# Sums of squares with tokens on partitions, and a row spread over partitions by products with the identity

## The chip, the cores and the metric

The kernel runs on one core of a Trainium2 chip. The metric is the device time of one execution in microseconds (us), and a kernel's time is the median of its runs. The engines that matter here are TensorE (PE; its weight loads have rows of their own, PEld), VectorE (DVE), ScalarE (ACT), and the queue that issues most loads, SyncE (SP). They run beside each other and wait for one another by semaphores. All data is float32. A float32 product stands in the trace as two matmul instructions, each with its own weight load, so 8 products are x16.

## What is computed

Two transformer blocks on 512 tokens of width 1024. What matters for the change are four RMS norms, over the whole width of each token:

```python
def rms_norm(x, g):
    xf = x.astype(jnp.float32)
    y = xf * lax.rsqrt(jnp.mean(jnp.square(xf), axis=-1, keepdims=True) + NORM_EPS)
    return (y * g.astype(jnp.float32)).astype(x.dtype)

# block 1
h = rms_norm(x, norm1_g[l]) * (1.0 + scale1) + shift1       # stage 0, then h @ w_in
h2 = rms_norm(x, norm2_g[l]) * (1.0 + scale2) + shift2      # stage 1, then router and 32 experts
# block 2
h = rmsnorm(x, norm1_g[l])                                  # stage 2, then h @ w_in
h = rmsnorm(x, norm2_g[l])                                  # stage 3, then h @ w_ffn_in
```

Between them lie a recurrence, two kinds of attention, a mixture of experts (all 32 experts' weights are streamed in) and a feed-forward part.

## The kernel before

The activations are held transposed: `xT` and `hT` are eight tiles of 128 features by 512 tokens. A norm needs one number for each token, that is, a row of 512 values that lies in all 128 partitions, since features are on partitions.

Each of the four stages goes the same way. ScalarE squares the eight tiles of `xT` (`square`, L811; in stage 2 L1023). TensorE multiplies each squared tile with a matrix of ones, 128x128, as the weights and the 512 tokens as the moving side (`sum_square`, L2066; stage 2 L2530), and adds the eight products in one PSUM bank: every partition then holds the same row of 512 sums. `root` (L816) takes the square root of all 128x512 values on ScalarE. VectorE takes the reciprocal of all 128x512 (L1317 in stage 0, L1590 in stage 1, L1263 in stages 2 and 3) and multiplies the eight tiles of `xT` by it (`scale_tiles` L1270 in stages 0 and 1, with ScalarE's `scale_shift` L821 behind it; `norm_plain` L1265 in stages 2 and 3). TensorE's next products wait for those tiles.

The order on each engine is written out by hand. These places matter:

- **Stage 0.** SyncE loads four chunks of `ada_w`. VectorE works through them one after the other, `ada(0)` to `ada(3)`: one instruction of L1302, six of L1304 and one of L1307 each. TensorE follows with `sum_mod(n)` (L2073): 4 products with a single moving column. The accumulators `acc` are two, so `ada(n)` from n = 2 waits for `mod_mm` to reach n - 1, which `sum_mod(n - 2)` gives. In TensorE's order all eight `sum_square(0, k)` stand ahead of `sum_mod(0)`.
- **Stage 1.** The output projection (`mixed_out`, L2391) makes eight tiles; VectorE adds each to `xT` (L1583), ScalarE squares it, and `sum_square(1, m - 2)` stands between the products of tile m and of tile m + 1. The last two sums follow. Behind the norm come the router's 32 products with 32 moving columns (L2425), transposes (L2049), a write of the rows to memory and their gather for the experts.
- **Stage 2.** The end of the experts' loop. The last products into eight banks (L2524) end together, VectorE adds them to `xT` (L1760), ScalarE squares, and the eight sums (L2530) stand by themselves. ScalarE waits for the last sum before it loads the table for the root.
- **Stage 3.** As stage 1, behind `w_o`: sums stand between the products of its tiles, 16 instructions each, and the table for the root is loaded ahead of the wait.

Of the kernel before, what the change touches and what calls it, by code (L numbers as in the profile page):

```python
# [7 lines left out]
ALU = mybir.AluOpType  # L8
# [7 lines left out]
P = 128  # L16
# [204 lines left out]
def program(nc, a, out):  # L221
# [38 lines left out]
    with ExitStack() as ctx:  # L260
# [27 lines left out]
        def A(i, n=1):  # L288
            return arena[:, i * T:(i + n) * T]
# [66 lines left out]
        up_wa, up_g = A(26), A(27)  # L356
        acc = [A(28), A(29)]
        rstd = A(30)
        KR = R(16, 8).rearrange("p (c j t) -> p c j t", c=4, j=2)
        ktT = R(24, 4).rearrange("p (c t) -> p c t", c=4)  # L360
        btT = R(28, 4).rearrange("p (c t) -> p c t", c=4)
# [433 lines left out]
        def _(act):  # L795
# [16 lines left out]

            def root(stage):
                if stage != 2:
                    act.wait_ge(ss_done, (1, 2, None, 3)[stage])
                act.activation(rstd, bank[SS_BANK[stage]][:, :], ACT.Sqrt, scale=1.0 / D, bias=eps(0)).then_inc(rs_ready, 1)  # L816

            def scale_shift(stage, shift):
                for k in range(KD):
# [344 lines left out]
        def _(dve):  # L1164
# [84 lines left out]
            def sum_w(m):  # L1249
# [8 lines left out]
                dve.wait_ge(sums_ready, 4 * m + 3)  # L1258
                dve.tensor_tensor(w_sum(m, 3), w_part(m, 1, 0), w_sum(m, 1), ALU.subtract).then_inc(sums_ready, 1)

            def norm_plain(stage, name):
                dve.wait_ge(rs_ready, stage + 1)
                link(dve.reciprocal(rstd, rstd))  # L1263
                for k in range(KD):
                    dve.scalar_tensor_tensor(out=hT[:, k, :], in0=xT[:, k, :], scalar=col(name, k), in1=rstd,  # L1265
                                             op0=ALU.mult, op1=ALU.mult).then_inc(h_ready, 1)

            def scale_tiles():
                for k in range(KD):
                    dve.tensor_tensor(hT[:, k, :], xT[:, k, :], rstd, ALU.mult).then_inc(scaled_ready, 1)  # L1270

            dve.wait_ge(tables_in, 32)
            dve.wait_ge(up_in, 64)
# [39 lines left out]

            for n in range(4):
                ada(n)
            dve.wait_ge(rs_ready, 1)
            link(dve.reciprocal(rstd, rstd))  # L1317
            modulation(0, 16, 4)
            dve.scalar_tensor_tensor(out=gain[:, :], in0=mod[:, 8:16], scalar=1.0, in1=vec[:, VEC_AT["norm1_g"]:VEC_AT["norm1_g"] + KD],
                                     op0=ALU.add, op1=ALU.mult).then_inc(scaled_ready, 1)  # L1320
            scale_tiles()
            def shift(m):

                b = plan.bank(("z", m))
# [255 lines left out]
            for m in range(KD):  # L1580
# [5 lines left out]

            dve.scalar_tensor_tensor(out=gain[:, :], in0=mod[:, 32:40], scalar=1.0, in1=vec[:, VEC_AT["norm2_g"]:VEC_AT["norm2_g"] + KD],
                                     op0=ALU.add, op1=ALU.mult).then_inc(scaled_ready, 1)
            dve.wait_ge(rs_ready, 2)
            link(dve.reciprocal(rstd, rstd))  # L1590
            scale_tiles()
            for t in range(NT):
                b = plan.bank(("lg", t))
                dve.wait_ge(filled, plan.at["lg", t] + 1)
# [446 lines left out]
        def _(pe):  # L2041
# [21 lines left out]

            def sum_square(stage, k):
                pe.wait_ge(sq_ready, (0, 1, None, 2)[stage] * KD + k + 1)
                ins = mm(bank[SS_BANK[stage]][:, :], ones, hT[:, k, :], start=(k == 0), stop=(k == KD - 1))  # L2066
                if k == KD - 1:
                    ins.then_inc(ss_done, 1)

            def sum_mod(n):  # L2070
                pe.wait_ge(ada_used, n + 1)
# [6 lines left out]
                sum_square(0, k)  # L2078
            for n in range(4):
                sum_mod(n)  # L2080
            def loaded(name):

                s = slot_of["win", name]
                pe.wait_ge(slot_in[s], 16 * load_of["win", name])
# [330 lines left out]

            for k in range(KD - 2, KD):
                sum_square(1, k)
            pe.wait_ge(moe_in, 16)
            for t in range(NT):
                b = plan.bank(("lg", t))  # L2420
# [78 lines left out]
            with pe.Fori(0, passes) as j:  # L2499
# [27 lines left out]
                            ins.then_inc(mix_mm, 1)  # L2527
                for k in range(KD):
                    pe.wait_ge(sq2_ready, j * KD + (k + 1))
                    ins = mm(bank[SS_BANK[2]][:, :], ones, square2[:, k, :], start=(k == 0), stop=(k == KD - 1))  # L2530
                ins.then_inc(mix_mm, 1)

            pe.wait_ge(x2_ready, 1)
            loaded2(pe, "q2")
            w = slot2("q2", KD, 512)
            for t in range(NT):
# [207 lines left out]
                    sum_square(3, m - 2)  # L2744
            for k in range(KD - 2, KD):
                sum_square(3, k)
            def half_product(m, n):

                key = ("gu", m, n)
                b = plan.bank(key)  # L2750
                pe.wait_ge(evac[b], plan.turn(key))
                left, right, summed = {
                    1: (w_part(m, 0, 0), h_part(0, 0), 0), 2: (w_part(m, 1, 0), h_part(1, 0), 0),
                    3: (w_sum(m, 3), h_part(1, 1), 4), 4: (w_part(m, 1, 1), h_sum(3), 0),
                    5: (w_sum(m, 0), h_sum(0), 1), 6: (w_sum(m, 1), h_sum(1), 3), 7: (w_sum(m, 2), h_sum(2), 2)}[n]
                if n == 1:
                    loaded2(pe, ("fi", m // 2))
                    pe.wait_ge(h_ready, 3 * KD + 4)
                elif n == 2:
                    pe.wait_ge(h_ready, 4 * KD)  # L2760
                elif n == 4:
                    pe.wait_ge(h_ready, 4 * KD + 4)
                else:
                    pe.wait_ge(h_ready, 4 * KD + {3: 0, 5: 1, 6: 3, 7: 2}[n])
                    pe.wait_ge(sums_ready, 4 * m + summed)
                for k in range(4):
                    ins = mm(bank[b][:, 0:HALF], left[:, k, :], right[:, k, :], start=(k == 0 and n in (1, 2, 5)), stop=(k == 3),  # L2767
                             skip_group_check=True)
                ins.then_inc(filled, 1)
# [68 lines left out]
```

## Time and profile before

| | us |
|---|---|
| median of 3 runs | 2682.32 (2679.11 to 2686.48) |
| the profiled execution | 2676.38 |
| its span | 2674.7 |
| TensorE busy | 2543.1 (95%) |
| VectorE busy | 964.0 (36%) |
| ScalarE busy | 432.5 (16%) |

A busy engine is one with an instruction of its own under way. The clock that TensorE was granted stands in the page and in its stretches as a share of full speed: 1.00 is 2.4 GHz and 0.50 is 1.2 GHz; a value between them says which part of the stretch each held. Idle time of an engine that isn't the bottleneck costs nothing, so the chain of waits has to be read beside the busy times.

### The profile page before, as it was taken

What the parts mean: (1) busy time and instruction counts of PE and PEld (TensorE: products, weight loads), DVE (VectorE), ACT (ScalarE), POOL (GpSimd) and SP (SyncE); (2) the same over time, 40 slices, a digit from 0 to 9 for tenths busy, and PEclk for the clock granted to TensorE, in tenths of its full rate; (3) what the DMA queues carried; (4) which work ended last, traced back from release to release, by engine and by line L of the source; (5) the groups of instructions that cost most, each with busy time, mean ns of one, the idle gap of its engine ahead of it and who ended that gap; (6) DMA issues with size and microseconds to landing.
All of it is one profiled execution on the core that took longest, in us unless ns stands there. A gap on an engine that the chain in (4) does not pass through costs nothing.

```text
span 2674.7 us, 49323 instructions
## 1 busy us (share of the span) xinstructions
PE 2543.1 (95%) x20809; PEld 1426.8 (53%) x20809; DVE 964.0 (36%) x1840; ACT 432.5 (16%) x864; POOL 129.7 (5%) x188
## 2 busy tenths in 40 slices
PE   5999999797999999999999999799999998999999
PEld 2444787644344444444444444435556644888888
DVE  5563655413222222222222222424145322555451
ACT  2411143412001010000000000011124301111100
POOL 0000000000000000010000010300000000000000
PEclk8999999897999999999999999799999999999999
DMA  7432000106999999999999999661110101121221
GB/s 270 154 126 95 3 2 1 65 1 270 370 410 410 408 409 407 408 410 409 407 406 408 409 409 408 238 217 63 53 74 32 32 32 63 63 95 63 87 65 53
DMA packets 142654, 555.42 MB, mean 208 GB/s; under 512 B 14672, under 2 KB 50544, under 8 KB 93152
## 3 DMA queue, kind: packets, MB, share of 16 engines
q1 hardware_dynamic: 127088, 515.22, 49.3%
q0 software_dynamic: 12896, 36.48, 4.1%
q10 hardware_dynamic: 2576, 2.36, 0.3%
q8 instruction: 71, 1.16, 0.2%
q14 instruction: 23, 0.19, 0.0%
HBM read 537.25 MB, written 16.78 MB: 207 GB/s over the span
## 4 chain that ended last, share of the span: by engine, by line
PE 91%; DVE 4%; ACT 2%; DMA 1%; issue 1%; POOL 0%; SPq 0%; ACTq 0%; POOLq 0%; DVEq 0%
PE psum L2477 25%; PE psum L2061 20%; PE psum L2494 13%; PE psum L2767 10%; PE psum L2796 5%; PE psum L2219 2%; PE psum L2391 2%; PE psum L2686 2%; PE psum L2663 1%; PE psum L2464 1%; PE psum L2333 1%; PE psum L2359 1%; PE psum L2641 1%; PE psum L2651 1%; DVE arena L1304 1%
## 5 line engine op out<-in xcount | busy, mean ns | idle before, releaser
L2477 PE MATMUL psum<-ring,arena 128*32 128x512 f32 x6144 | 668.0, 594 | 3.6 <-ACT arena L1005 3.6
L2477 PEld LDWEIGHTS psum<-ring,arena 128*32 128x32 f32 x6144 | 196.7, 110 | 446.4 <-issue 446.0
L2494 PE MATMUL psum<-ring,arena 128*32 128x256 f32 x6144 | 339.8, 381 | 2.1 <-DVE arena L1696 2.1
L2061 PE MATMUL psum<-hT,ring 128*128 128x512 f32 x752 | 337.3, 605 | 3.3 <-ACT hT L821 3.3
L2494 PEld LDWEIGHTS psum<-ring,arena 128*32 128x32 f32 x6144 | 197.4, 110 | 132.8 <-issue 3.6
L2061 PEld LDWEIGHTS psum<-hT,ring 128*128 128x128 f32 x752 | 143.6, 194 | 179.9 <-issue 177.9
L1680 DVE TENSOR_TENSOR arena<-psum,hT 128x768 f32<-128x768 f32 x32 | 30.6, 957 | 536.1 <-PE psum L2477 536.1
L1011 ACT ACTIVATE arena<-arena 128x768 f32<-128x768 f32 x32 | 27.1, 846 | 844.3 <-DVE arena L1682 844.3
L2767 PE MATMUL psum<-ring 128*128 128x256 f32 x704 | 159.1, 379 | 0.5 <-ACT arena L807 0.5
L2767 PEld LDWEIGHTS psum<-ring 128*128 128x128 f32 x704 | 133.7, 190 | 19.1 <-ACT arena L807 0.9
L2767 PE MATMUL psum<-hT,ring 128*128 128x256 f32 x528 | 122.6, 383 | 7.9 <-DVE hT L1265 7.1
L807 ACT ACTIVATE arena<-psum 128x256 f32<-128x256 f32 (+1 forms) x119 | 55.8, 478 | 423.0 <-PE psum L2061 296.3
L2767 PEld LDWEIGHTS psum<-hT,ring 128*128 128x128 f32 x528 | 101.2, 192 | 23.0 <-issue 7.9
L2796 PE MATMUL psum<-arena,ring 128*128 128x256 f32 x488 | 107.1, 379 | 0.6 <-DVE xT L2013 0.6
L1702 DVE COPY arena<-psum 128x768 f32<-128x768 f32 x32 | 30.6, 958 | 210.9 <-PE psum L2494 210.9
L2061 PE MATMUL psum<-ring,hT 128*128 128x512 f32 (+1 forms) x256 | 98.1, 544 | 6.5 <-DVE hT L1265 6.5
L2796 PEld LDWEIGHTS psum<-arena,ring 128*128 128x128 f32 x488 | 92.6, 190 | 13.5 <-DVE xT L2013 1.0
L753 POOL DMA_INDIRECT arena<-h_rows,small x34 | 34.7, 1022 | 1317.1 <-issue 671.6
L2061 PE MATMUL psum<-arena,ring 128*128 128x512 f32 x192 | 84.6, 593 | 1.8 <-DVE arena L1944 1.8
L762 POOL DMA_DIRECT2D expert_rows<-arena x128 | 71.2, 557 | 279.1 <-issue 266.8
L2061 PEld LDWEIGHTS psum<-ring,hT 128*128 128x128 f32 x256 | 47.1, 208 | 55.7 <-issue 54.1
L1214 DVE TENSOR_TENSOR arena<-arena,psum 128x256 f32<-128x256 f32 x66 | 27.6, 419 | 115.9 <-PE psum L2767 91.3
(390 smaller groups left out, 2592.9 us busy)
## 6 DMA issues: line engine op xcount, KB each, us to landing
ring<-in_exp_w SPq DMA_DIRECT2D x384, 1024.0 KB, 15.6
ring<-in_w_in SPq DMA_DIRECT2D x15, 2048.0 KB, 8.1
ring<-in_ada_w SPq DMA_DIRECT2D x12, 2048.0 KB, 8.1
ring<-in_w_ffn_in SPq DMA_DIRECT2D x22, 1024.0 KB, 7.7
expert_rows<-arena POOLq DMA_DIRECT2D x128, 96.0 KB, 6.0
ring<-in_w_ffn_out SPq DMA_DIRECT2D x8, 1408.0 KB, 6.8
ring<-in_w_out SPq DMA_DIRECT2D x2, 2048.0 KB, 7.9
ring<-in_w_o SPq DMA_DIRECT2D x2, 2048.0 KB, 8.0
```

The lines of the kernel that those rows point to most:

```text
L753: pool.indirect_dma_start(XR, None, h2_d, bass.IndirectOffsetOnAxis(ap=slot_token[0:CAP, 0:1], axis=0)).then_inc(rows_in, 16)
L762: pool.dma_start(dst, Y[q * SG:(q + 1) * SG]).then_inc(y_out, 16)
L807: act.activation(args[0], bank[plan.bank(key)][:, :] if len(args) < 3 else args[2], args[1], **kw)\
L1680: dve.tensor_tensor(G, *half(0), ALU.add).then_inc(moe_chain, 1)
L2061: ins = mm(dst, l, r, start=(i == 0), stop=(i == len(parts) - 1))
L2219: ins = mm(dst[ps, h * HD:(h + 1) * HD], left[ps, h, :], right[ps, h, :], start=True, stop=True)
L2391: ins = mm(bank[b][:, :], wo_slot(k // 4)[:, k % 4, m * P:(m + 1) * P], mixT(k), start=(k == 0), stop=(k == KD - 1))
L2477: ins = mm(bank[s][q * SG:(q + 1) * SG, :], XG[:, k, s * SG:(s + 1) * SG], w[:, q], start=(k == 0), stop=(k == KD - 1))
L2494: ins = mm(bank[3 + s // 2][q * SG:(q + 1) * SG, (s % 2) * 256:(s % 2 + 1) * 256], aT2k[:, s, k // 2, k % 2, :], w2_slot(k)[:, q * 256:(q ...
L2686: ins = mm(bank[b][:, :], l, r, start=(i == 0), stop=(i == len(parts) - 1))
L2767: ins = mm(bank[b][:, 0:HALF], left[:, k, :], right[:, k, :], start=(k == 0 and n in (1, 2, 5)), stop=(k == 3), skip_group_check=True)
L2796: ins = mm(bank[b][:, 0:HALF], left, right, start=(k == 0 and n in (1, 2, 5)), stop=(k == HK - 1), skip_group_check=True)
```

## The change

The squared tile becomes the weights and one column of ones the moving side. A product then gives 128 sums, one for each token of the tile's quarter, on 128 partitions; four quarters make a 128x4 tile of sums (`SS_BANK`, columns 0 to 3). So each sum is 4 products with one moving column where it was 1 with 512. The root and the reciprocal work on these 128x4 values (`rms`). A new step on TensorE, `spread_rms`, then multiplies each column, broadcast over 128 columns as the weights, with the identity, which puts the row of 512 values on all partitions in PSUM bank 4 (`rstd_rows`); VectorE's multiplications read it there. The chain gains two hand-overs: VectorE to TensorE (`rs_ready`, an even value), and TensorE to VectorE (`ss_done`, `ROWS`).

```diff
+        rms = rstd[:, 0:NT]
+        rstd_rows = bank[4][:, :]
+        ROOT, ROWS = (1, 3, None, 6), (2, 4, 5, 7)
...
-                    act.wait_ge(ss_done, (1, 2, None, 3)[stage])
-                act.activation(rstd, bank[SS_BANK[stage]][:, :], ACT.Sqrt, scale=1.0 / D, bias=eps(0)).then_inc(rs_ready, 1)
+                    act.wait_ge(ss_done, ROOT[stage])
+                act.activation(rms, bank[SS_BANK[stage]][:, 0:NT], ACT.Sqrt, scale=1.0 / D, bias=eps(0)).then_inc(rs_ready, 1)
...
+            def turn_over(stage):
+                dve.wait_ge(rs_ready, 2 * stage + 1)
+                dve.reciprocal(rms, rms).then_inc(rs_ready, 1)
+
             def norm_plain(stage, name):
-                dve.wait_ge(rs_ready, stage + 1)
-                link(dve.reciprocal(rstd, rstd))
+                turn_over(stage)
+                dve.wait_ge(ss_done, ROWS[stage])
                 for k in range(KD):
-                    dve.scalar_tensor_tensor(out=hT[:, k, :], in0=xT[:, k, :], scalar=col(name, k), in1=rstd,
+                    dve.scalar_tensor_tensor(out=hT[:, k, :], in0=xT[:, k, :], scalar=col(name, k), in1=rstd_rows,
...
-            def scale_tiles():
+            def scale_tiles(stage):
+                dve.wait_ge(ss_done, ROWS[stage])
                 for k in range(KD):
-                    dve.tensor_tensor(hT[:, k, :], xT[:, k, :], rstd, ALU.mult).then_inc(scaled_ready, 1)
+                    dve.tensor_tensor(hT[:, k, :], xT[:, k, :], rstd_rows, ALU.mult).then_inc(scaled_ready, 1)
...
             for n in range(4):
                 ada(n)
-            dve.wait_ge(rs_ready, 1)
-            link(dve.reciprocal(rstd, rstd))
+            turn_over(0)
             modulation(0, 16, 4)
...
-                ins = mm(bank[SS_BANK[stage]][:, :], ones, hT[:, k, :], start=(k == 0), stop=(k == KD - 1))
+                for t in range(NT):
+                    ins = mm(bank[SS_BANK[stage]][:, t:t + 1], hT[:, k, t * P:(t + 1) * P], ones[:, 0:1],
+                             start=(k == 0 and t == 0), stop=(k == KD - 1), skip_group_check=True)
                 if k == KD - 1:
                     ins.then_inc(ss_done, 1)
+
+            def spread_rms(stage):
+                pe.wait_ge(rs_ready, 2 * stage + 2)
+                for t in range(NT):
+                    ins = mm(bank[4][:, t * P:(t + 1) * P], rms[:, t:t + 1].to_broadcast([P, P]), ident, start=True, stop=True)
+                ins.then_inc(ss_done, 1)
...
             for n in range(4):
                 sum_mod(n)
+            spread_rms(0)
...
             for k in range(KD - 2, KD):
                 sum_square(1, k)
+            spread_rms(1)
```

In stage 2 the sums (L2530) change in the same way and `spread_rms(2)` stands behind the wait for `x2_ready`; in stage 3 `spread_rms(3)` stands behind the last sum.

The start of TensorE's order, before. L2066 is a sum of squares, L2073 is `sum_mod`, L2061 the first product with `w_in`:

```order
L2066 MATMUL psum<-hT,cst 128x512 [waits sq_ready,tables_in]
L2066 MATMUL psum<-hT,cst 128x512 [waits sq_ready] x7
L2073 MATMUL psum<-cst,arena 128x1 [waits ada_used]
L2073 MATMUL psum<-cst,arena 128x1 x3
...
L2061 MATMUL psum<-hT,ring 128x512 [waits h_ready,slot_in0]
```

The same place now, where L2073 is a sum of squares, L2087 is `sum_mod` and L2081 is `spread_rms`:

```order
L2073 MATMUL psum<-cst,hT 128x1 [waits sq_ready,tables_in]
L2073 MATMUL psum<-cst,hT 128x1 x3
L2073 MATMUL psum<-cst,hT 128x1 [waits sq_ready]
...
L2087 MATMUL psum<-cst,arena 128x1 [waits ada_used]
L2087 MATMUL psum<-cst,arena 128x1 x3
L2081 MATMUL psum<-cst,arena 128x128 [waits rs_ready]
L2081 MATMUL psum<-cst,arena 128x128 x3
L2067 MATMUL psum<-hT,ring 128x512 [waits h_ready,slot_in0]
```

The eight wide products have become 32 with one column, all ahead of `sum_mod(0)`, and four products stand between the last `sum_mod` and the projection.

VectorE in stage 0, before, from `ada(2)` on:

```order
L1302 TENSOR_SCALAR arena<-ring,small 128x512 [waits mod_mm,slot_in4]
L1304 SCALAR_TENSOR_TENSOR arena<-ring,small,arena 128x512 [waits dve_chain] x6
L1307 SCALAR_TENSOR_TENSOR arena<-ring,small,arena 128x512 [waits dve_chain]
...
L1317 RECIPROCAL arena<-arena 128x512 [waits rs_ready]
L1312 TENSOR_TENSOR mod<-psum,vec 128x16 [waits mod_mm,dve_chain]
L1319 SCALAR_TENSOR_TENSOR gain<-mod,vec 128x8 [waits dve_chain]
L1270 TENSOR_TENSOR hT<-xT,arena 128x512 x8
```

And now:

```order
L1310 TENSOR_SCALAR arena<-ring,small 128x512 [waits mod_mm,slot_in4]
L1312 SCALAR_TENSOR_TENSOR arena<-ring,small,arena 128x512 [waits dve_chain] x6
L1315 SCALAR_TENSOR_TENSOR arena<-ring,small,arena 128x512 [waits dve_chain]
...
L1266 RECIPROCAL arena<-arena 128x4 [waits rs_ready]
L1320 TENSOR_TENSOR mod<-psum,vec 128x16 [waits mod_mm]
L1326 SCALAR_TENSOR_TENSOR gain<-mod,vec 128x8 [waits dve_chain]
L1278 TENSOR_TENSOR hT<-xT,psum 128x512 [waits ss_done]
L1278 TENSOR_TENSOR hT<-xT,psum 128x512 x7
```

The order is the same; the reciprocal is short, and the first multiplication has a wait for TensorE in front. The wait of `ada(2)` for `mod_mm` stood there before.

## Rows read from the trace of the kernel before

**Rows 1.** The page: the chain that ended last, by engine.
```profile
PE 91%; DVE 4%; ACT 2%; DMA 1%; issue 1%; POOL 0%; SPq 0%; ACTq 0%; POOLq 0%; DVEq 0%
```

**Rows 2.** Timeline of stage 1: start, length, engine, line, instructions [idle before].
```profile
608.12 2.79 PE L2066 MATMUL psum<-hT,cst 128*128 128x512 f32 x6
...
609.10 0.63 ACT L811 ACTIVATE hT<-xT 128x512 f32<-128x512 f32 x1 [3.66 <-DVE xT L1583]
...
610.95 0.69 ACT L816 ACTIVATE arena<-psum,cst 128x512 f32<-128x512 f32 x1 [1.22 <-PE psum L2066]
611.67 3.35 DVE L1590 RECIPROCAL arena<-arena 128x512 f32<-128x512 f32 x1 [2.53 <-ACT arena L816]
...
616.74 13.84 PE L2425 MATMUL psum<-arena,hT 128*128 128x32 f32 x64 [5.83 <-ACT hT L821]
...
635.22 2.36 PE L2061 MATMUL psum<-arena,cst 128*128 128x32 f32 x20
```

**Rows 3.** Timeline of stage 2: sums, table, first multiplication.
```profile
1737.86 7.13 PE L2530 MATMUL psum<-arena,cst 128*128 128x512 f32 x16
...
1745.16 1.28 ACT L816 ACT_TABLE_LOAD   x1 [2.75 <-PE psum L2530]
...
1750.57 5.39 DVE L1265 SCALAR_TENSOR_TENSOR hT<-xT,vec,arena 128x512 f32<-128x512 f32 x8
```

**Rows 4.** Timeline of stage 3: last sums, table, first multiplication.
```profile
2258.61 2.74 PE L2066 MATMUL psum<-hT,cst 128*128 128x512 f32 x6
...
2260.18 1.28 ACT L816 ACT_TABLE_LOAD   x1
...
2265.59 5.39 DVE L1265 SCALAR_TENSOR_TENSOR hT<-xT,vec,arena 128x512 f32<-128x512 f32 x8
```

**Rows 5.** Timeline of TensorE from the program's start.
```profile
20.27 9.71 PE L2066 MATMUL psum<-hT,cst 128*128 128x512 f32 x16 [20.27 <-ACT hT L811]
...
31.32 1.05 PE L2073 MATMUL psum<-cst,arena 128*128 128x1 f32 x8 [0.56 <-DVE arena L1307]
...
43.14 1.87 PE L2073 MATMUL psum<-cst,arena 128*128 128x1 f32 x8 [4.04 <-DVE arena L1307]
```

**Rows 6.** Stretch of stage 0: from-to, busy time of each engine, granted clock, DMA.
```profile
30.00:40.00 10.00, 3.68 (x23) 3.42 (x23) 9.57 (x15) 0.69 (x1) 0.00 (x0) 0.62 1.07 376
```

**Rows 7.** Timeline of VectorE in stage 0: `ada(2)`, and the multiplications.
```profile
31.18 0.48 DVE L1302 TENSOR_SCALAR arena<-ring,small 128x512 f32<-128x512 f32 x1
...
46.67 3.69 DVE L1270 TENSOR_TENSOR hT<-xT,arena 128x512 f32<-128x512 f32 x6
```

**Rows 8.** Source lines L990 and L1615: duration min/median/max, ns.
```profile
L990 ACT ACTIVATE arena<-arena x1: 215/215/215, 638.1 to 638.1; 128x16 f32<-128x16 f32 x1
...
L1615 DVE RECIPROCAL arena<-arena x1: 178/178/178, 638.6 to 638.6; 128x4 f32<-128x4 f32 x1
```

**Rows 9.** Timeline of stage 2: products with 128 moving columns, at either clock.
```profile
1731.24 3.78 PE L2524 MATMUL psum<-cst,arena 128*128 128x128 f32 x16 [1.21 <-DVE arena L1755]
...
1735.86 2.05 PE L2524 MATMUL psum<-cst,arena 128*128 128x128 f32 x16 [0.84 <-DVE arena L1755]
```

**Rows 10.** Stretches of stage 1, behind the last sum and in the router.
```profile
614.00:617.00 3.00, 0.26 (x2) 0.29 (x2) 2.97 (x5) 1.22 (x2) 0.00 (x0) 0.84 1.02 431
...
624.00:628.00 4.00, 4.00 (x20) 4.00 (x21) 0.00 (x0) 0.00 (x0) 0.00 (x0) 0.50 1.01 422
```

**Rows 11.** Stretches of stage 2, at the sums' start and behind their end.
```profile
1735.00:1738.00 3.00, 2.15 (x18) 2.00 (x18) 2.42 (x4) 0.80 (x2) 0.00 (x0) 0.90 0.99 365
...
1748.00:1751.00 3.00, 0.00 (x0) 0.00 (x0) 2.96 (x2) 0.00 (x0) 0.54 (x2) 0.71 1.07 255
```

**Rows 12.** Stretches: behind groups of single-column products; then in one of 128x24 products.
```profile
111.00:115.00 4.00, 4.00 (x11) 1.82 (x10) 3.82 (x6) 0.00 (x0) 0.00 (x0) 1.00 0.00 0
...
158.60:162.00 3.40, 3.40 (x5) 1.34 (x5) 3.33 (x7) 0.00 (x0) 0.00 (x0) 0.51 0.99 375
...
1829.00:1831.00 2.00, 2.00 (x12) 2.00 (x11) 1.90 (x7) 0.00 (x0) 0.00 (x0) 0.50 0.00 0
```

More of the change, by code:

```diff
@@ L1320, in _ @@
                                      op0=ALU.add, op1=ALU.mult).then_inc(scaled_ready, 1)
-            scale_tiles()
+            scale_tiles(0)
             def shift(m):
@@ L1588, in _ @@
                                      op0=ALU.add, op1=ALU.mult).then_inc(scaled_ready, 1)
-            dve.wait_ge(rs_ready, 2)
-            link(dve.reciprocal(rstd, rstd))
-            scale_tiles()
+            turn_over(1)
+            scale_tiles(1)
             for t in range(NT):
@@ L2529, in _ @@
                     pe.wait_ge(sq2_ready, j * KD + (k + 1))
-                    ins = mm(bank[SS_BANK[2]][:, :], ones, square2[:, k, :], start=(k == 0), stop=(k == KD - 1))
+                    for t in range(NT):
+                        ins = mm(bank[SS_BANK[2]][:, t:t + 1], square2[:, k, t * P:(t + 1) * P], ones[:, 0:1],
+                                 start=(k == 0 and t == 0), stop=(k == KD - 1), skip_group_check=True)
                 ins.then_inc(mix_mm, 1)
             pe.wait_ge(x2_ready, 1)
+            spread_rms(2)
             loaded2(pe, "q2")
@@ L2746, in _ @@
                 sum_square(3, k)
+            spread_rms(3)
             def half_product(m, n):
```

## The prediction, on record before the changed kernel ran

> **What bounds the kernel now.** I read the page first: of the chain that ended last, 91% is TensorE and only 4% VectorE and 2% ScalarE [rows 1]. So an edit that shortens work on VectorE and ScalarE can gain only where TensorE stands still for it. Then I read the timeline of each norm, and then the granted clock around it, because TensorE's rest and its kind of work both change there.
>
> In stage 1 the last sums of squares end at 610.91, the root takes 0.69 on 128x512, the reciprocal 3.35, and the router's first product starts at 616.74 after 5.83 of idle time [rows 2]. In stage 2 the sums end at 1744.99 (1737.86 + 7.13), a table load of 1.28 follows, and the first multiplication starts at 1750.57, 5.58 behind the sums [rows 3]. In stage 3 the sums end at 2261.35, but the root is held by the table load until 2261.46, and the first multiplication starts at 2265.59 [rows 4]. In these three the root and the reciprocal, about 4.1 together, lie wholly on the path.
>
> Stage 0 is different. VectorE makes the `ada` accumulators there without a pause: `ada(2)` starts at 31.18 and `ada(3)` ends at 43.1, when the last `sum_mod` group can start (43.14) [rows 5, 7]. The reciprocal stands behind that and the multiplications start at 46.67 [rows 7].
>
> **Prices.** At the full clock 20 small products took 2.36 [rows 2] and 8 single-column ones 1.05 [rows 5]: each further one costs (2.36 - 1.05) / 12 = 0.109, and a group has a tail of about 0.18. At half clock 64 with 32 columns took 13.84 [rows 2] and 8 with one column 1.87 [rows 5]: each costs (13.84 - 1.87) / 56 = 0.214, with a tail of 0.16. These products are bound by their weight loads, since the number of columns makes no difference. The wide instructions cost 7.13 / 16 = 0.45 [rows 3]. A tile's sum is now 8 instructions, 8 x 0.109 = 0.87, against 2 x 0.45 = 0.90 before; at half clock 8 x 0.214 = 1.71, twice as much, as for the wide ones. So at a given clock the new sums cost what the old ones cost, and the whole question is the clock.
>
> `spread_rms` is 8 instructions of 128 moving columns. Sixteen such took 2.05 at nearly full clock and 3.78 at half [rows 9]: 8 take 1.05 or 2.05 with the tail. The small root is priced by 128x16, 0.22, and the small reciprocal by 128x4, 0.18 [rows 8]. Each hand-over costs some 0.04. VectorE's read from PSUM I cost at nothing: the trace has no multiplication of this form apart, but the kernel's scale-and-add of `xT` from PSUM runs at the same pace as its likes; the bound is 0.1 per tile, and only the first tile counts.
>
> **Which clock.** Two things are seen. Single-column products did not hold the clock up: in stage 0 the last wide product ends at 29.98, groups of single-column ones follow, and the clock of the stretch 30 to 40 averages 0.62, which is full speed until 32.4 and half from there [rows 5, 6]. And narrow products did not raise it: through the 64 router products, without a gap between them, it stayed at 0.50 (1.2 GHz) [rows 10], and in a run of 128x24 products it fell to 0.50 [rows 12]. Behind wide work the clock fell at 616.0 (5.1 after the end) in stage 1 [rows 10] and at 1749.3 (4.3 after) in stage 2 [rows 11]. So it falls 2.4 to 5.1 after the last wide work; I take 4.0.
>
> **Stage 0: 4.8 slower.** The 16 wide instructions took 9.71 [rows 5] where 16 took 7.13 in stage 2; the 2.6 between them is six instructions at half clock, after which the clock came up. Now nothing wide comes. The 64 single-column instructions take 64 x 0.214 + 0.16 = 13.9, from 20.27 to 34.1. All of `sum_mod(0)` is queued behind them on TensorE and ends 1.7 later, at 35.8. `ada(2)` waits for it and starts at 35.9 and not at 31.18: 4.7 late. The wait was there before, met at 30.8, just in time. Then `ada(3)` ends at 47.8, the reciprocal is done at 48.0, `sum_mod(3)` and the spread are 16 instructions, 16 x 0.214 + 0.16 = 3.6, to 51.4, and the multiplications start at 51.5, against 46.67. What the short reciprocal saves here is eaten by that last pair of groups, which the long one used to cover. Behind it the path is TensorE's projection, so the 4.8 passes through. Bounds: 4.3 to 5.3.
>
> A rule of the Trainium skill speaks against this term. "TensorE: Matmul & The Clock Gate", section "LDWEIGHTS (loading the stationary operand)", gives a weight load as its columns divided by 1.2 in ns, 107 ns for 128, with no dependence on the clock. By it the 64 would take 6.8, `ada(2)` would not be held, and stage 0 would be 1.4 faster; the whole change would come to about 9 us faster, with 2.8 in stage 2 and 2.5 in stages 1 and 3 each. The trace disagrees: the same kind of product takes 0.109 in one place and 0.214 in the other [rows 2, 5], so I give that way no more than its part in the first rival.
>
> **Stage 1: 1.8 faster.** The last square is ready at 609.73 [rows 2], its 8 instructions end near 610.85, where the old ones ended. Then root 0.22, reciprocal 0.18, spread 1.05 or 2.05 and the hand-overs: the first multiplication starts at 612.5 to 613.5 against 611.67 + 3.35 = 615.02. That is 2.5 or 1.5 faster; with the last wide product now at 608.1 the clock falls around the spread, so 2.0. I take 0.2 off for twelve changes between wide and single-column products in stages 1 and 3, and the same in stage 3. The router still starts at half clock, so its 13.84 stays.
>
> **Stage 2: 1.3 slower.** The clock had come up just before the sums (0.90 over 1735 to 1738) [rows 11]. Now the last wide work ends where the sums start, at 1737.86. With 4.0 at full clock 37 instructions are done, 27 remain at 0.214, and the end is 1747.8, which is 2.8 late; by a fall after 5.1 or 2.4 it is 1.8 or 4.4, and 6.7 if the clock is low from the start. Behind the sums: 0.17 to the table, 1.28, root 0.22, reciprocal 0.18, spread 2.05 at half clock, hand-overs 0.13: 4.03 against 5.58, or 1.55 faster. Net 1.3 slower, bounds 0.2 and 5.2.
>
> **Stage 3: 1.8 faster.** The root starts at 2261.46 as before, held by the table, and the first multiplication starts 0.22 + 0.18 + 1.05 or 2.05 + 0.13 later, at 2263.05 to 2264.05 against 2265.59: 2.5 or 1.5, middle 2.0, less the 0.2.
>
> **Sum.** 4.8 - 1.8 + 1.3 - 1.8 = 2.5 slower. The profiled execution took 2676.38, so 2678.9 on its own scale; the median of the runs shown, 2682.32, lies 5.9 above it, so I predict 2684.8. The bounds of the terms (4.3 to 5.3, -2.4 to -1.2, 0.2 to 5.2, -2.4 to -1.2) add up to -0.3 and +8.1, so this case alone gives 2682 to 2690.5.
>
> **Rivals.**
> First, the clock is not lost: it comes up under single-column products as it did under wide ones, and stays. Then stage 0's sums end where they ended (24 instructions at half clock and 40 at full, 9.7), `ada(2)` isn't held, and the start of the multiplications is 43.14 + 3.6, 0.1 late. Stages 1, 2 and 3 gain 2.5 each: 7.4 faster, 2674.9. The page on TensorE in the Trainium skill (section "What's actually happening") says that the chip sets the clock by how busy TensorE has been; if any product counts as busy, this is the outcome. Against it stand the router's products at 0.50 [rows 10]. Chance 0.09.
>
> Second, beyond that, the shorter rest lets the clock survive into what follows: the router's 64 at 64 x 0.109 + 0.18 = 7.2 and not 13.84, 6.6 faster, and at most 2.6 in stage 2 and in stage 3, what the recovery cost in stage 0. With the first rival 19 faster, 2663. For it: in stage 1 TensorE's rest shrinks from 5.8 to about 3.3 with a spread in it. Against: the clock already falls under narrow products. Chance 0.04.
>
> Third, clearly slower: in stages 1 and 3 the groups of eight single-column instructions between the wide ones pull the clock down in the middle of dense work. Such a fall was seen once right behind such a group: 0.51 over 3.4 us of wide products [rows 12], which costs half, 1.7. There are twelve groups; from four falls on this adds 6.8 or more and gives 2691.6. Against it: behind another group the clock held at 1.00 [rows 12], and 8 wide instructions, some 3.6 us, stand between two groups in stage 1, and 16 in stage 3. Chance 0.10.
>
> **How the numbers follow.** The forecast has 0.77. A measurement of this kernel can tell 0.3%, or 8 us, from no change. All of the forecast but 0.02 at its top lies within that, and so does most of the first rival. Faster: 0.04 of the second rival and 0.03 of the first. Slower: 0.08 of the third and 0.02 of the forecast. The rest, 0.83, is no change that can be told. The range leaves out the second rival and the third beyond 2692, and reaches down to the first: 2675 to 2692.
>
> **What would show it.** In the profile after: 64 single-column products in about 13.9 at the start and a wait of VectorE before `ada(2)` of near 4.7 would prove the first term; the start of the multiplications at 51.5 its size. In stage 1 the first multiplication 1.6 to 2.6 behind the sums' end, where it was 4.1. In stage 2 sums of more than 8 us with a clock that falls during them. Wrong would be: a clock that rises during the sums of stage 0 (first rival), router products in less than 10 us (second), or stretches at 0.50 between 586 and 608 or 2210 and 2258 (third).

## The result, and the profile after

The changed kernel takes 2687.56 us (median of 22 runs, 2683.10 to 2689.46), the kernel before 2681.29 on the same chip (median of 22, 2676.43 to 2686.62). The ratio is 1.0022, with an interval of 1.0016 to 1.0028: 6.3 us slower, 4.3 to 7.5 by the interval. The forecast was 2.5 slower at 2684.8, and a range of 2675 to 2692. The direction was right, and so were the largest term and its cause; the size was off by 3.8, most of it in stage 1.

The page first: the chain that ended last, and the busy time of the engines.

```profile
PE 2560.8 (95%) x21033; PEld 1464.0 (54%) x21033; DVE 952.0 (35%) x1840; ACT 430.6 (16%) x864; POOL 129.0 (5%) x188
...
PE 93%; DVE 2%; ACT 2%; DMA 1%; issue 1%; POOL 1%; SPq 0%; ACTq 0%; POOLq 0%; DVEq 0%
```

VectorE's share of the chain fell from 4% to 2% [rows 1] and its busy time from 964.0 to 952.0. Both are what the change aims at. TensorE's busy time rose by 17.7, from 2543.1. The work was moved from an engine with slack to the one without. Not all of the 17.7 is the change's: the profiled execution before was one of the quicker ones (4.9 below its median), the one after an ordinary one (2688.33, 0.8 above its median).

To find the places, I took the distance between two instructions that both kernels have, around each norm, in both traces. Each term is "after" less "before", in us:

| place | before | after | term |
|---|---|---|---|
| stage 0: first sum to first projection | 28.08 | 33.06 | +4.98 |
| stage 1: first sum to the experts' first product | 69.40 | 70.00 | +0.60 |
| stage 2: first sum to first projection | 13.61 | 15.46 | +1.85 |
| stage 3: first sum to first feed-forward product | 48.48 | 47.18 | -1.30 |
| sum | | | +6.13 |

The sum agrees with the difference of the medians, 6.3. Each term is from one execution, though, and in other kernels with the same code in a stage a term moved by up to 0.9 (the last table of the experiments). The two profiled spans differ by 12.0 (2674.7 and 2686.7). The other 5.9 lie in code that is the same in both, and 5.1 of them between the first projection and stage 1's first sum: 538.31 before and 543.43 after. That is chance and not a late effect of the new stage 0. In the traces of five more kernels with the old stage 0 this stretch took 537.8 to 543.5, and in three more with the one-column form 538.2 to 540.7. Within it stretches at half clock fall differently from one execution to the next: over the 300 us from the same point of the program on, the granted clock was 0.95 in one and 0.94 in the other, over the next 80 it was 0.81 and 0.78. These are the stretches of before (200 on) and of after (205 on):

```profile
200.00:500.00 300.00, 275.88 (x3315) 211.00 (x3314) 155.13 (x299) 82.13 (x165) 0.00 (x0) 0.95 0.09 29
500.00:580.00 80.00, 68.92 (x229) 41.41 (x230) 19.33 (x44) 25.50 (x63) 0.00 (x0) 0.81 0.08 28
```
```profile
205.00:505.00 300.00, 276.95 (x3301) 210.77 (x3300) 153.94 (x296) 80.65 (x163) 0.00 (x0) 0.94 0.08 29
505.00:585.00 80.00, 67.06 (x234) 42.21 (x234) 20.61 (x46) 26.93 (x64) 0.00 (x0) 0.78 0.09 29
```

**Stage 0.** TensorE's timeline after, which answers to [rows 5], and then VectorE's, which answers to [rows 7]:

```profile
20.25 13.78 PE L2073 MATMUL psum<-cst,hT 128*128 128x1 f32 x64 [20.25 <-ACT hT L814]
33.89 3.55 PE L2087 MATMUL psum<-cst,arena 128*128 128x1 f32 x16
...
47.81 1.87 PE L2087 MATMUL psum<-cst,arena 128*128 128x1 f32 x8 [4.04 <-DVE arena L1315]
49.54 2.05 PE L2081 MATMUL psum<-cst,arena 128*128 128x128 f32 x8
53.31 7.24 PE L2067 MATMUL psum<-hT,ring 128*128 128x512 f32 x10 [1.72 <-ACT hT L824]
```
```profile
35.85 0.49 DVE L1310 TENSOR_SCALAR arena<-ring,small 128x512 f32<-128x512 f32 x1 [4.63 <-PE psum L2087]
...
47.67 0.17 DVE L1266 RECIPROCAL arena<-arena 128x4 f32<-128x4 f32 x1
...
51.63 4.87 DVE L1278 TENSOR_TENSOR hT<-xT,psum 128x512 f32<-128x512 f32 x8 [1.54 <-PE psum L2081]
```

The sums took 13.78 in place of 9.71, VectorE stood 4.63 before `ada(2)`, and its multiplications started at 51.63 in place of 46.67.

**Stage 1.** TensorE after (answers to [rows 2]), and VectorE's first multiplication:

```profile
618.37 2.73 PE L2073 MATMUL psum<-cst,hT 128*128 128x1 f32 x24
621.67 1.83 PE L2081 MATMUL psum<-cst,arena 128*128 128x128 f32 x8 [0.56 <-DVE arena L1266]
625.22 13.83 PE L2441 MATMUL psum<-arena,hT 128*128 128x32 f32 x64 [1.72 <-ACT hT L824]
```
```profile
621.44 0.18 DVE L1266 RECIPROCAL arena<-arena 128x4 f32<-128x4 f32 x1 [2.04 <-ACT arena L819]
623.53 4.87 DVE L1278 TENSOR_TENSOR hT<-xT,psum 128x512 f32<-128x512 f32 x8 [1.92 <-PE psum L2081]
```

From the sums' end to the first multiplication are now 2.4 (623.53 - 621.10), where it was 4.1. The router starts 4.11 behind the sums and not 5.83. But the experts' first product comes 41.53 behind the router's first, and before it came 39.32 behind (656.06 - 616.74). The chain of waits shows what lies between, before and after (start, duration, what):

```profile
636.38 10.74 DMA h_rows<-arena
...
649.09 4.25 DMA arena<-h_rows,small
...
656.06 23.07 PE psum L2477 x192
```
```profile
645.22 12.62 DMA h_rows<-arena
...
659.81 4.21 DMA arena<-h_rows,small
```

Behind the sums' end the write of the rows was issued 1.4 sooner (24.1 in place of 25.5), but it took 1.9 longer.

**Stage 2.** TensorE after (answers to [rows 3]), ScalarE's root, and stretches from the sums' start and from 1752 on:

```profile
1748.01 10.40 PE L2547 MATMUL psum<-cst,arena 128*128 128x1 f32 x64
1760.49 2.05 PE L2081 MATMUL psum<-cst,arena 128*128 128x128 f32 x8 [2.08 <-DVE arena L1266]
1763.47 11.92 PE L2067 MATMUL psum<-ring,hT 128*128 128x512 f32 x21 [0.93 <-DVE hT L1272]
```
```profile
1758.58 1.28 ACT L819 ACT_TABLE_LOAD   x1 [6.01 <-PE psum L2547]
1759.88 0.26 ACT L819 ACTIVATE arena<-psum,cst 128x4 f32<-128x4 f32 x1
```
```profile
1748.00:1751.80 3.80, 3.80 (x35) 3.79 (x34) 3.80 (x6) 3.66 (x6) 0.00 (x0) 1.00 1.05 396
1752.00:1758.00 6.00, 6.00 (x30) 6.00 (x30) 0.51 (x2) 0.57 (x1) 4.80 (x5) 0.50 1.07 376
```

The clock fell 3.8 into the sums, without a gap in TensorE's work: 35 instructions passed in the 3.8 us before, 30 in 6 us behind. The sums took 10.40 and not 7.13; the multiplications follow their end by 4.17 (1762.58 - 1758.41) and not 5.58.

**Stage 3.** TensorE and VectorE after (answer to [rows 4]):

```profile
2271.27 2.73 PE L2073 MATMUL psum<-cst,hT 128*128 128x1 f32 x24
2274.66 2.08 PE L2081 MATMUL psum<-cst,arena 128*128 128x128 f32 x8 [0.66 <-DVE arena L1266]
2279.65 5.54 PE L2787 MATMUL psum<-hT,ring 128*128 128x256 f32 x14 [2.91 <-DVE hT L1272]
```
```profile
2276.78 5.36 DVE L1272 SCALAR_TENSOR_TENSOR hT<-xT,vec,psum 128x512 f32<-128x512 f32 x8 [2.17 <-PE psum L2081]
```

2.78 behind the sums' end, where it was 4.24; the spread ran at half clock (2.08).

### The profile page after: what moved, and what is told of

It is laid out like the page before. It is cut to its first block, busy times and chain, and to the rows that moved or that the text cites. A ratio compares the mean times of both kernels' runs of the same rounds, so it can differ in the third digit from the quotient of the medians.

```text
span 2686.7 us, 49770 instructions
## 1 busy us (share of the span) xinstructions
PE 2560.8 (95%) x21033; PEld 1464.0 (54%) x21033; DVE 952.0 (35%) x1840; ACT 430.6 (16%) x864; POOL 129.0 (5%) x188
## 4 chain that ended last, share of the span: by engine, by line
PE 93%; DVE 2%; ACT 2%; DMA 1%; issue 1%; POOL 1%; SPq 0%; ACTq 0%; POOLq 0%; DVEq 0%
PE psum L2493 25%; PE psum L2067 20%; PE psum L2510 13%; PE psum L2787 10%; PE psum L2816 5%; PE psum L2234 2%; PE psum L2705 2%; PE psum L2406 2%; PE psum L2682 1%; PE psum L2480 1%; PE psum L2073 1%; PE psum L2374 1%; PE psum L2348 1%; PE psum L2660 1%; PE psum L2670 1%
```

## The experiments

They were run in three batches, each beside the kernel before on one chip. Medians are of 12 runs or more; the difference to the kernel before is given with its interval, in us. Terms of a stage are distances as in the table above, from one trace of each kernel.

### One stage alone, and all but one

In the first kernel only stage 0 has the new form, in the second all but stage 0. The edit is a choice by stage, with the old instructions behind `else`:

```diff
+        NEW = (0,)        # second kernel: (1, 2, 3)
...
-                for t in range(NT):
-                    ins = mm(bank[SS_BANK[stage]][:, t:t + 1], hT[:, k, t * P:(t + 1) * P], ones[:, 0:1], ...)
+                if stage in NEW:
+                    for t in range(NT):
+                        ins = mm(bank[SS_BANK[stage]][:, t:t + 1], hT[:, k, t * P:(t + 1) * P], ones[:, 0:1], ...)
+                else:
+                    ins = mm(bank[SS_BANK[stage]][:, :], ones, hT[:, k, :], start=(k == 0), stop=(k == KD - 1))
```

> The kernel before, with the new sums, root, reciprocal and spread in stage 0 alone. Theory (the clock stays low under single-column products, so the queue in front of sum_mod(0) is long): sums 20.3 to 34.1, ada(2) at 35.9, first multiplication at 51.6, against 46.7; nothing else moves, so 5 us slower than before (ratio 1.0018). Rival (the loss of 6 us is spread over all four stages, from the added hand-overs to TensorE and back): a quarter of it, 1.5 us slower.

Measured: 2689.82 against 2680.74, +4.8 to +10.2. Its stage 0 term is +4.98, the same as in the full change, as the theory has it. The median lies 9.1 above the kernel before, more than the 5 expected and more than the full change's 6.3, but the interval reaches down to both.

> The changed kernel with stage 0 as it was; stages 1, 2 and 3 are new. Theory: stages 1 and 3 gain 1.6 and 1.3, stage 2 loses 1.3 to 2 with its clock, so within 2 us of the kernel before, and 5 less than the changed one. Rival (hand-overs): 4.5 us slower than before. Third possibility: the 2 us by which the measured 6.3 exceeds the sum of the four stages lies in work behind them, then this one is 1 to 3 slower than before.

Measured: 2684.65, 0.0 to +7.2, with a median 3.9 above the kernel before where at most 2 was expected; the terms add up to 1.2. Its stage 0 term is -0.05, and the projection starts at 48.35, to the hundredth where it was. So stage 0's loss comes from stage 0's edit alone. Stage 1 keeps +1.01 at the experts although its router starts 4.36 behind the sums.

### 128 columns of ones in place of one

The instructions, their count and their order stay; only the moving side is 128 columns wide, and each quarter's sums stand in 128 equal columns, of which the root reads every 128th.

```diff
-                    ins = mm(bank[SS_BANK[stage]][:, t:t + 1], hT[:, k, t * P:(t + 1) * P], ones[:, 0:1],
+                    ins = mm(bank[SS_BANK[stage]][:, t * P:t * P + COLS], hT[:, k, t * P:(t + 1) * P], ones[:, 0:COLS],
...
-                act.activation(rms, bank[SS_BANK[stage]][:, 0:NT], ACT.Sqrt, scale=1.0 / D, bias=eps(0)).then_inc(rs_ready, 1)
+                act.activation(rms, bank[SS_BANK[stage]][:, 0:T:P], ACT.Sqrt, scale=1.0 / D, bias=eps(0)).then_inc(rs_ready, 1)
```

> The changed kernel, but every sum multiplies with all 128 columns of ones and not with one; the root reads each 128th column. The same count of instructions and weight loads, and the same results. Theory (only the clock matters): at one clock each instruction costs what it cost (0.109 or 0.214); in stage 0 the clock comes up after some 5 us as under the wide products, the sums end near 30, ada(2) starts at 31.2, the first multiplication at 46.8; in stage 2 the clock holds and the sums take 7.2; in all 5 to 7 us faster than before. Rival (number of weight loads, or hand-overs): 6 slower than before, like the changed kernel; second rival (128 columns don't raise it either): the same 6 slower.

Measured: 2678.75, -4.8 to +0.5, some 8 to 9 below the changed kernel, and the two intervals don't meet. By the median it is 2.0 faster than before and not 5 to 7: stage 1 gave nothing here either. TensorE's timeline at the start, and in stage 2:

```profile
20.13 9.56 PE L2074 MATMUL psum<-cst,hT 128*128 128x128 f32 x64 [20.13 <-ACT hT L815]
29.52 0.95 PE L2088 MATMUL psum<-cst,arena 128*128 128x1 f32 x8
...
1741.12 7.41 PE L2548 MATMUL psum<-cst,arena 128*128 128x128 f32 x64
1750.61 1.13 PE L2082 MATMUL psum<-cst,arena 128*128 128x128 f32 x8 [2.08 <-DVE arena L1267]
```

The same 64 instructions take 9.56 where one column took 13.78, and 7.41 where it took 10.40. This is the run that shows the cause: with the same count of instructions, weight loads and hand-overs, the sums with 128 columns are faster, and the clock tells why. In stage 0 it came up at 24.7, in the trace's record of it; in the changed kernel it came up at 58.8, 5.5 behind the projection's start. In stage 2 it held through the sums. At full clock a wide moving side costs almost nothing here: 7.41 / 64 = 0.116 for an instruction with 128 columns, 0.109 with one. Stages 2 and 3 are 2.05 and 2.21 faster than before, by the profile.

### sum_mod(0) ahead of the last sums

Only TensorE's order in stage 0 is changed: `sum_mod(0)` behind the third sum and not behind the eighth.

```diff
-            for k in range(KD):
-                sum_square(0, k)
-            for n in range(4):
-                sum_mod(n)
+            for k in range(3):
+                sum_square(0, k)
+            sum_mod(0)
+            for k in range(3, KD):
+                sum_square(0, k)
+            for n in range(1, 4):
+                sum_mod(n)
```

> The changed kernel with sum_mod(0) moved in TensorE's order from behind the eight sums of stage 0 to behind the third. Theory (what costs is only that ada(2) waits for sum_mod(0) behind the sums): the sums are as long as before this edit, near 14 us, but ada(2) starts at 31.2 and the first multiplication at 47, so 4.7 less than the changed kernel, 1 to 2 slower than before. Rival (the long low clock itself delays the projection behind it): it stays 5 or more slower than before.

Measured: 2684.91, +0.8 to +7.0. VectorE in stage 0:

```profile
31.12 0.48 DVE L1310 TENSOR_SCALAR arena<-ring,small 128x512 f32<-128x512 f32 x1
...
37.57 0.49 DVE L1310 TENSOR_SCALAR arena<-ring,small 128x512 f32<-128x512 f32 x1 [0.46 <-PE psum L2087]
...
47.44 4.87 DVE L1278 TENSOR_TENSOR hT<-xT,psum 128x512 f32<-128x512 f32 x8 [1.54 <-PE psum L2081]
```

`ada(2)` starts at 31.12 and no longer at 35.85, and the multiplications at 47.44 and not at 51.63, though the sums and `sum_mod(0)` together are as slow as before, at half clock. So 4.2 of stage 0's 5.0 were the wait of `ada(2)` for a product that stood behind the sums in TensorE's order. What is left, 0.82, is a wait of 0.46 at `ada(3)` and the last pair of groups. The rival, that the low clock delays the projection by itself, is out by the term: it would have left 5 or more. The median is 4.2 above the kernel before, more than the 1 to 2 expected, with 1 to 2 inside the interval; the terms give 2.2.

### The first expert's second loads held back

The forecast's gain of stage 1 was missing, and the suspect was the write of the rows, on a memory system that the first expert's loads fill (share 1.01 of the 16 engines while the router runs [rows 10]). In three kernels the four loads of the first expert's second matrix wait for that write: in the kernel before, in the changed one, and in the one with 128 columns.

```diff
             load_w1(0, 0)
+            sp.wait_ge(h2_out, 16)
             load_w2(0, 0)
```

> The kernel before, with the last four of the twelve 1 MB expert loads that SyncE starts ahead of the router held until the write of the token rows to memory (h_rows) has landed. Theory (the DMA is full from the first expert load on, and the write lands some 39 us behind that load's start whatever the router does): the write takes 6 to 8 us and not 10.7, but the gather stays within 1 us of where it was, since the slot numbers are ready only then: 0 to 1 us faster than before. Rival (what gives stage 1's gain back is the clock in the router, not the DMA): the write is shorter, and nothing else.

> The changed kernel with the same hold of four loads. Theory: from the router's first product to the experts' first product it takes 39 us as in the kernel before and not 41.5, so stage 1's gain of 1.6 to 2.2 comes through: 2.5 less than the changed kernel, 3.8 slower than before. Rival (clock): still 41.5, and 6 slower than before.

> Sums with all 128 columns of ones as in e3, and the four loads held. Theory: e3's gain plus some 2.5 to 3: 5 to 7 us faster than before, the fastest of all. Rival (the loads are not what gives it back): 2 faster, like e3.

Measured: 2688.38 (+2.1 to +7.8), 2688.50 (+3.2 to +8.6) and 2679.10 (-5.9 to -0.3), against 2683.09. None of the three did what was expected: 5.3 slower and not up to 1 faster, 5.4 slower and not 3.8, 4.0 faster and not 5 to 7. By the traces holding the loads costs 4.6, 3.0 and 1.9 in stage 1. But they tell where the gain went. The issues of the write in the first and the second of them (KB, us to landing), and the gather in the chain of waits:

```profile
h_rows<-arena ACTq DMA_DIRECT2D x1, 2048.0 KB, 7.9
...
648.00 9.28 DMA arena<-h_rows,small
```
```profile
h_rows<-arena ACTq DMA_DIRECT2D x1, 2048.0 KB, 6.4
...
652.58 9.49 DMA arena<-h_rows,small
```

The write takes 7.9 and 6.4, not 10.74 and 12.62, and is off the chain; instead the held loads run into the gather, 9.3 to 9.5 where it took 4.2. This collision is what the expectations left out. From the sums' end to the experts' first product, in all traces:

| kernel | sums' end to router | router to experts | together |
|---|---|---|---|
| before | 5.83 | 39.32 | 45.15 |
| changed | 4.11 | 41.53 | 45.64 |
| 128 columns | 3.44 | 42.50 | 45.94 |
| sum_mod(0) ahead | 3.54 | 42.75 | 46.29 |
| all but stage 0 | 4.36 | 41.67 | 46.03 |
| stage 1 alone | 4.28 | 41.08 | 45.36 |
| stage 0 alone (stage 1 old) | 5.83 | 39.80 | 45.63 |
| stages 2 and 3, 128 columns (stage 1 old) | 5.83 | 39.61 | 45.44 |
| stages 2 and 3, one column (stage 1 old) | 5.83 | 39.70 | 45.53 |
| before, loads held | 5.83 | 43.94 | 49.77 |
| changed, loads held | 4.36 | 44.29 | 48.65 |
| 128 columns, loads held | 3.44 | 44.36 | 47.80 |

With the loads as they are, the sum is 45.2 to 46.3 whether the router starts 5.83 or 3.44 behind the sums: what it starts earlier comes back further on. In all nine kernels the write ends 38.3 to 39.5 behind the issue of the first expert load, so a write that is issued sooner only takes longer, 12.2 to 13.5 in the new stage 1 and 9.3 to 10.7 in the old one. With four loads held it ends 35.8, 32.9 and 32.2 behind that issue. So the loads decide when it ends.

The gather waits for two things, this write and the slot numbers that are worked out behind the router. In the kernel before the write came last. In the three other kernels with the old stage 1 it took 10.0, 9.4 and 9.3, and the chain went through the slot numbers, with the same sum. The gather starts 2.0 behind the write's end where the write comes last, and 2.2 to 2.8 behind it in these three. So the two ends lie within a us of each other, and an earlier router moves only one of them.

With the loads held, the middle column stands still within 0.4, and the gain arrives: 1.1 with one column and 2.0 with 128. It doesn't pay, since holding costs 4.6 in the kernel before.

### Stages 2 and 3 with 128 columns, and with one

> Stages 0 and 1 as before; stages 2 and 3 new, with 128 columns of ones. Theory: each of the two gains 2.2, since the clock holds through the sums and the spread, and stage 1 had nothing to give: 4.5 faster than before. Rival (the new chain gains only in the profiles, or the clock behind it takes it back): within 1 of before.

Measured: 2675.74 against 2683.09, -8.9 to -3.8, the lowest median of all, 7.4 below the kernel before where 4.5 was expected. Its stages can't be read from its trace, so it was run again, beside the same kernel with one column, and beside one with only stage 1 changed. The edits are the choice by stage with `NEW = (2, 3)` and `NEW = (1,)`, and the 128 columns from above.

> The change in stages 2 and 3 alone, with 128 columns of ones, a second time for its profile. Stages 0 and 1 are the old code. Theory: the short chain behind the sums is worth its 1.5 to 2.5 us at each of the two stages, since wide columns keep the clock up: ledger 0 until the experts' end, about -2.3 in stage 2 and -2.3 in stage 3; the median 4 to 7 below the kernel before. Rival (the first result was chance among clock levels): within 2 us of the kernel before.

Measured: 2678.05 against 2682.11, -6.4 to -0.5, by the medians 4.1 faster as expected. Its stage 2 and the last products of stage 3:

```profile
1742.56 7.41 PE L2565 MATMUL psum<-cst,arena 128*128 128x128 f32 x64
...
2266.15 1.16 PE L2099 MATMUL psum<-cst,arena 128*128 128x128 f32 x8 [0.57 <-DVE arena L1273]
```

> The same kernel with one column of ones as in the changed kernel. Theory: stage 2 is 1 to 2 us slower than before (its single-column sums run at a falling clock), stage 3 1.3 to 1.8 faster; the median within 3 us of the kernel before, and 3 to 6 above the 128-column version of this batch. Rival (the columns of the sums do not matter, the rest of the change decides): the two medians within 1 us of each other.

Measured: 2679.17, -5.6 to +0.5. The same places:

```profile
1737.37 10.26 PE L2564 MATMUL psum<-cst,arena 128*128 128x1 f32 x64
...
2264.44 2.08 PE L2098 MATMUL psum<-cst,arena 128*128 128x128 f32 x8 [0.57 <-DVE arena L1272]
```

In these two profiles the columns are worth 4.7: -2.06 against +1.71 in stage 2, -2.21 against -1.30 in stage 3. Stage 2's part is seen in every trace, +1.71 to +2.45 with one column in five kernels and -1.90 to -2.06 with 128 in three. Stage 3's part isn't: two kernels with one column have -2.22 there. The medians lie only 1.1 apart, nearer to the rival's 1 than to the 3 to 6 expected, and neither interval is narrower than 5.9. So the medians don't confirm the 4.7 and can't rule it out; the difference of 8 to 9 between the changed kernel and its 128-column version, which has stage 0's 4.7 in it too, does carry.

> The change in stage 1 alone, one column, as in the changed kernel. Theory: the router starts 1.3 to 1.8 us earlier, but the experts' first product comes where it did (the write of the rows lands about 39 us behind the first expert load whatever the router does): 0 to +1 at the experts, the median within 3 us of the kernel before. Rival (the router's gain reaches the experts): -1.6 at the first expert product. Second rival (the twelve changes between wide and single-column products cost clock): stretches at 0.50 between 575 and 608, the router later than before.

Measured: 2682.60, -0.8 to +6.2. The router starts 4.28 behind the sums, and the experts' first product comes 0.33 later than before by the distance from the first sum, not earlier: the first theory. No gain is there, and a loss isn't shown either, since the three kernels with the old stage 1 have +0.29 to +0.49. The write took 12.24, in this chain of waits:

```profile
637.51 12.24 DMA h_rows<-arena
...
651.73 4.28 DMA arena<-h_rows,small
```

### The terms against the medians

Terms from one profile of each kernel, differences of medians with their intervals:

| kernel | stage 0 | stage 1 | stage 2 | stage 3 | sum | measured |
|---|---|---|---|---|---|---|
| changed | +4.98 | +0.60 | +1.85 | -1.30 | +6.1 | +4.3 to +7.5 |
| stage 0 alone | +4.98 | +0.49 | +0.74 | 0.00 | +6.2 | +4.8 to +10.2 |
| all but stage 0 | -0.05 | +1.01 | +2.45 | -2.22 | +1.2 | 0.0 to +7.2 |
| 128 columns | +0.28 | +1.01 | -2.05 | -2.21 | -3.0 | -4.8 to +0.5 |
| sum_mod(0) ahead | +0.82 | +1.26 | +2.31 | -2.22 | +2.2 | +0.8 to +7.0 |
| before, loads held | 0.00 | +4.63 | -0.01 | 0.00 | +4.6 | +2.1 to +7.8 |
| changed, loads held | +4.99 | +3.62 | +2.19 | -1.31 | +9.5 | +3.2 to +8.6 |
| 128 columns, loads held | +0.26 | +2.87 | -1.90 | -2.20 | -1.0 | -5.9 to -0.3 |
| stages 2 and 3, 128 columns | +0.13 | +0.29 | -2.06 | -2.21 | -3.9 | -6.4 to -0.5 |
| stages 2 and 3, one column | -0.03 | +0.38 | +1.71 | -1.30 | +0.8 | -5.6 to +0.5 |
| stage 1 alone | -0.01 | +0.33 | -0.01 | 0.00 | +0.3 | -0.8 to +6.2 |

Nine of the eleven sums lie in their intervals. Of the two that don't, one misses by 0.3 and one by 0.9; the latter's cause stays open. A term also moves by chance: the kernel with stage 0 alone has the old code in stages 1 and 2, and +0.49 and +0.74 there, and stage 3's one-column form has -1.30 in three kernels and -2.22 in two, as the clock falls before or behind the spread.

## Why the prediction was right in direction and short in size

**Which clock.** Right. The forecast rested on single-column products neither raising the clock nor holding it, as it had read from the trace of before. In stage 0 they took 13.78 / 64 = 0.215 each, in stage 2 the clock fell 3.8 us after the last 128-column product (forecast 4.0).

**Stage 0, +4.8.** Right: +4.98, with the wait of 4.63 (forecast near 4.7), the sums in 13.78 (13.9) and the multiplications at 51.63 (51.5). By the rule for LDWEIGHTS in the Trainium skill ("TensorE: Matmul & The Clock Gate", section "LDWEIGHTS (loading the stationary operand)") the 64 would have taken 6.8, by an estimate from its 107 ns; the trace decides against it here.

**Stage 1, -1.8.** This step failed, and the term lies outside its bounds of -2.4 to -1.2. It failed at "the first multiplication starts at 612.5 to 613.5", which was priced correctly (the router came 1.72 sooner by the gap, 1.6 with the sums' own 0.12 more) but was taken as the gain. It was never followed to the next thing that TensorE waits for. That lay in the profile of before: the write of 2 MB that took 10.74 on the chain, while the DMA share stood at 1.01 to 1.02 in the router [rows 10]. The write ends near 39 us after the first expert load is issued (38.7 before, 39.1 after, by 608.47 and 618.73 as the loads' issues and 647.12 and 657.84 as its ends), and that issue does not wait for the norm: it stands 2.4 ahead of the sums' end in both. The term is +0.60 and not -1.8: 2.4 of the 3.6 that the sum was short. "DMA: Bandwidth & Descriptors" in the Trainium skill (section "Issuing engines are not separate DMA queues") says that transfers started by different engines run on the same 16 DMA engines and interleave; the trace agrees, 12.6 beside all twelve loads and 6.4 with four of them held.

**Stage 2, +1.3.** Right within its bounds, which are 5 us wide: +1.85. The sums took 10.40 where 9.94 was forecast, what follows 4.17 where 4.03 was.

**Stage 3, -1.8.** -1.30, within its bounds of -2.4 to -1.2. The spread ran at half clock, 2.08, the dearer of its two prices (1.05 and 2.05), since the clock fell at the sums' end in this execution. In two other kernels with one column (all but stage 0, and `sum_mod(0)` ahead) the term was -2.22.

**The sum.** It came out 3.6 short and still lies within its bounds of -0.3 to +8.1. That is luck: stage 1's miss of 2.4 found room in stage 2's wide bounds. The forecast also took 8 us as the least that can be told from no change; with 22 runs of each kernel the 6.3 is told, by an interval of 4.3 to 7.5. That VectorE's read from PSUM costs nothing was right: eight multiplications took 5.36 in stages 2 and 3, where [rows 3, 4] have 5.39.

**The rivals.** The first (the clock is not lost) is seen in the version with 128 columns and not in this kernel, and its 7.4 faster isn't seen there either: the terms give 3.0, since stage 1 yields no gain. The second is out: the router's 64 products took 13.83. The third too: the granted clock was 1.00 over all wide products among which the groups stand, here in stages 1 and 3 after:

```profile
586.00:600.00 14.00, 14.00 (x40) 6.80 (x39) 2.25 (x3) 1.89 (x3) 0.00 (x0) 1.00 0.00 0
600.00:618.00 18.00, 18.00 (x67) 9.91 (x66) 3.00 (x4) 2.52 (x4) 0.00 (x0) 1.00 0.00 0
2231.00:2271.00 40.00, 40.00 (x124) 20.25 (x123) 3.44 (x5) 3.15 (x5) 0.00 (x0) 1.00 0.00 0
```

## What to carry to other kernels

Follow a gain to the next wait of the engine that sets the end, and beyond: here a norm that ended 1.7 us sooner only made a transfer on full DMA engines 1.9 longer. Where weight loads set the pace, a narrow moving side saves no time and can cost the clock: 64 instructions took 13.78 with one column and 9.56 with 128. Make it as wide as is free. And when a group of instructions gets slower, look at what stands behind it in its engine's order: most of the loss in stage 0 was one small group of products that another engine waited for.

## What the runs showed that was not expected

The sums of the changed kernel and of its 128-column version differ in the width of the moving side alone. Count and order are the same, TensorE was as busy in both, and the clock came up during the sums in one and not in the other. These are the stretches from 20 to 30 of the changed kernel and of the one with 128 columns:

```profile
20.00:30.00 10.00, 9.76 (x46) 9.79 (x47) 9.57 (x14) 5.02 (x9) 0.00 (x0) 1.00 1.05 387
```
```profile
20.00:30.00 10.00, 9.87 (x69) 9.90 (x70) 9.57 (x14) 5.17 (x9) 0.00 (x0) 1.00 1.05 387
```

TensorE was busy for 9.76 and 9.87 of the 10 us, but passed 46 instructions in one and 69 in the other. The clock column reads 1.00 in both and must not be believed here: the trace's record of the clock has no entry before its first rise (58.8 and 24.7), and the view shows what has no entry as full speed. The duration of one instruction, 0.214 or 0.109, tells it.

128 columns of ones in stages 2 and 3 alone beat the kernel before twice, with ratios of 0.9976 (0.9967 to 0.9986) and 0.9987 (0.9976 to 0.9998): medians 7.4 and 4.1 us lower.
